# One mean-square product on all partitions, and half 1's residuals earlier, in a decoder trunk

## The diff under test

The first norm (m = 1) and the final one keep the old way. At the three boundaries between, one product of the squares with a 128 x 128 matrix of 1/1024 gives the mean square of all 288 columns on every partition; ScalarE takes the root of 288 columns into SBUF and VectorE the reciprocal in place; the diagonals and the spreading product are gone, and `normalise` reads the factor from SBUF. The product for half 1 stands after the seventh of eight channel blocks of the first pair of tiles, where the two old ones stood in the second pair. The residuals 10 and 11 of half 1 and their squares move into the normalising of half 0, and the two half splits of the weight block behind it.

```diff
--- before.py
+++ after.py
@@ -80,7 +80,7 @@
         BLK = sb("gate_w", [P, 2, KH, P])
         IDN = sb("ident", [P, P])
         ONE = sb("ones", [P, P])
-        AVG = sb("avg", [P, 1])
+        AVG = sb("avg", [P, P])
         EPST = sb("eps", [P, 1])
         STD = sb("std", [P, 6])
         RST = sb("rstd", [P, 6])
@@ -103,7 +103,7 @@
         SQ0 = [NS[:, 0:TOK], CUR[:, 0:TOK]]
         T1 = [wk(3)[:, 0:TOK], wk(5)[:, 0:TOK]]
         DIAG0 = WORK[:, 13 * PADW:13 * PADW + 6 * P].rearrange("p (i n) -> p i n", i=6)
-        DIAG = [wk(4)[:, 0:3 * P].rearrange("p (i n) -> p i n", i=3), wk(10)[:, 0:3 * P].rearrange("p (i n) -> p i n", i=3)]
+        RS = [wk(4)[:, 0:HALF], wk(10)[:, 0:HALF]]
         NSR = WORK[:, 7 * PADW:7 * PADW + 6 * P].rearrange("p (i n) -> p i n", i=6)
         FGB = WORK[:, 0:D]
         XROW = WORK[:, 0:6 * D].rearrange("p (a n) -> p a n", a=6)
@@ -153,9 +153,6 @@
 
         def stat_bank(h):
             return PS[:, B_R + h, 400:406]
-
-        def diag(m, h):
-            return DIAG0[:, 3 * h:3 * h + 3] if m == 1 else DIAG[h]
 
         def acc_of(m, h):
             return halves(ACC0 if m == 1 else ACC)[:, h]
@@ -433,15 +430,20 @@
 
                 pe.wait_ge(acc_ready, m * 2 + (h - 1))
                 for t0, w, c in half_tiles(h):
-                    last = T.matmul(stat_bank(h)[0:w, c:c + 1], acc_of(m, h)[:, t0:t0 + w], AVG[:],
+                    last = T.matmul(stat_bank(h)[0:w, c:c + 1], acc_of(m, h)[:, t0:t0 + w], AVG[:, 0:1],
                                     start=True, stop=True)
                 last.then_inc(stat_done, 1)
 
+            def norm_mean(m, h):
+
+                pe.wait_ge(acc_ready, m * 2 + (h - 1))
+                T.matmul(PS[:, B_R + h, 0:HALF], AVG[:], acc_of(m, h), start=True, stop=True).then_inc(stat_done, 1)
+
             def norm_spread(m, h):
 
-                pe.wait_ge(diag_ready, m * 2 + (h - 1))
+                pe.wait_ge(diag_ready, h + 1)
                 for t0, w, c in half_tiles(h):
-                    last = T.matmul(PS[:, B_R + h, t0:t0 + w], ONE[0:w, :], diag(m, h)[0:w, c - 3 * h, 0:w],
+                    last = T.matmul(PS[:, B_R + h, t0:t0 + w], ONE[0:w, :], DIAG0[0:w, c, 0:w],
                                     start=True, stop=True)
                 last.then_inc(rs_done, 1)
 
@@ -527,18 +529,14 @@
                     def after(h, i, k):
                         if (h, i, k) == (1, 0, KX - 3):
                             pe.wait_ge(*free)
-                            norm_stats(m, 0)
-                        if (h, i, k) == (1, 1, 2):
-                            norm_spread(m, 0)
+                            norm_mean(m, 0)
                     return after
 
                 def norm_in_quad(m):
 
                     def after(h, i, k):
-                        if (h, i, k) == (0, 2, 2):
-                            norm_stats(m, 1)
-                        if (h, i, k) == (0, 2, KX - 2):
-                            norm_spread(m, 1)
+                        if (h, i, k) == (0, 0, KX - 2):
+                            norm_mean(m, 1)
                     return after
 
                 between = norm_in_jobs(l * 2 + 2, (gate_read, l * 8 + 8))
@@ -632,6 +630,10 @@
                 A(STD[0:HS, 3 * h + 2:3 * h + 3], stat_bank(h)[0:HS, 3 * h + 2:3 * h + 3], ACT.Sqrt,
                   bias=EPST[0:HS, :]).then_inc(std_ready, 1)
 
+            def root_mean(m, h):
+                act.wait_ge(stat_done, m * 2 + (h - 1))
+                A(RS[h], PS[:, B_R + h, 0:HALF], ACT.Sqrt, bias=EPST[:]).then_inc(std_ready, 1)
+
             def square(e, i):
                 act.wait_ge(x_ready, e * 12 + (i + 1))
                 if i < 4:
@@ -660,20 +662,20 @@
                 m = e + 2
                 for i in range(4, 8):
                     square(e, i)
-                std(m, 0)
+                root_mean(m, 0)
                 square(e, 8)
                 norm_round(m, sh, 0, 0)
                 split(*split0)
                 square(e, 9)
                 norm_round(m, sh, 0, 1)
                 norm_round(m, sh, 0, 2)
+                square(e, 10)
+                norm_round(m, sh, 0, 3)
+                square(e, 11)
                 split_halves(*split1, part=0)
-                norm_round(m, sh, 0, 3)
                 split_halves(*split1, part=1)
-                square(e, 10)
-                square(e, 11)
                 between()
-                std(m, 1)
+                root_mean(m, 1)
                 for p in range(4):
                     norm_round(m, sh, 1, p)
 
@@ -922,10 +924,15 @@
                 c = 3 * h
                 dve.wait_ge(std_ready, m * 2 + (h - 1))
                 step(V.reciprocal(RST[:, c:c + 3], STD[:, c:c + 3]))
-                if m <= 2 * L:
-                    V.tensor_tensor(diag(m, h), IDN[:].rearrange("p (u n) -> p u n", u=1).broadcast_to([P, 3, P]),
+                if m == 1:
+                    V.tensor_tensor(DIAG0[:, c:c + 3], IDN[:].rearrange("p (u n) -> p u n", u=1).broadcast_to([P, 3, P]),
                                     RST[:, c:c + 3].rearrange("p (i u) -> p i u", u=1).broadcast_to([P, 3, P]),
                                     ALU.mult).then_inc(diag_ready, 1)
+
+            def inverse_root(m, h):
+
+                dve.wait_ge(std_ready, m * 2 + (h - 1))
+                step(V.reciprocal(RS[h], RS[h]))
 
             def seqs(t, p, h):
                 return t[:, 2 * p:2 * p + 2, 1 + h * HB:1 + (h + 1) * HB].rearrange("p k (b u) -> p k b u", u=1)\
@@ -934,12 +941,13 @@
             def normalise(m, sh, h, fill):
 
                 n = m * 8 - 8 + h * 4
-                rs = PS[:, B_R + h, 0:HALF].rearrange("p (u n) -> p u n", u=1).broadcast_to([P, 2, HALF])
+                rs = (PS[:, B_R + h, 0:HALF] if m == 1 else RS[h]).rearrange("p (u n) -> p u n", u=1).broadcast_to([P, 2, HALF])
 
                 def scaled(p):
                     V.tensor_tensor(halves(T1[p % 2]), k_pair(X, p, h), rs, ALU.mult).then_inc(t1_ready, 1)
                     dve.wait_ge(t1_ready, n + (p + 1))
-                dve.wait_ge(rs_done, max(m * 2 - 1 + h, 2))
+                if m == 1:
+                    dve.wait_ge(rs_done, 2)
                 scaled(0)
                 for p in range(5):
                     if p < 4:
@@ -995,7 +1003,10 @@
                     half_residual(l, e, t, c, i)
                     sum_square(e, i - 1)
                 sum_square(e, 7)
-                rstd(e + 2, 0)
+                if e < 2 * L - 1:
+                    inverse_root(e + 2, 0)
+                else:
+                    rstd(e + 2, 0)
                 half_residual(l, e, t, c, 8)
 
             def end_and_norm(l, e, t, c, split0, split1, sh):
@@ -1011,14 +1022,15 @@
                     if p == 2:
                         sum_square(e, 8)
                         sum_square(e, 9)
+                        half_residual(l, e, t, c, 10)
                     if p == 3:
-                        split_half(m, *split1, 0)
+                        half_residual(l, e, t, c, 11)
+                        sum_square(e, 10)
                 normalise(m, sh, 0, fill)
-                for i in (10, 11):
-                    half_residual(l, e, t, c, i)
-                    sum_square(e, i)
+                sum_square(e, 11)
+                split_half(m, *split1, 0)
                 split_half(m, *split1, 1)
-                rstd(m, 1)
+                inverse_root(m, 1)
                 normalise(m, sh, 1, lambda p: None)
 
             def conv3(out, row, w):
```

## The computation

```python
def rmsnorm(x, g):
    y = xf * lax.rsqrt(jnp.mean(xf * xf, axis=-1, keepdims=True) + EPS)
    return (y * g)

def layer(x, c, ...):
    hn = rmsnorm(x, norm1_g) * (1.0 + sc1) + sh1
    proj = hn @ w_in
    ...
    x = x + g1 * mix                      # mix = concat(lru_out, sc_out) @ w_out
    hn2 = rmsnorm(x, norm2_g) * (1.0 + sc2) + sh2
    u, v = jnp.split(hn2 @ ffn_w_up, 2, axis=-1)
    ...
    return x + g2 * ((jax.nn.gelu(uc) * v) @ ffn_w_down)
y = rmsnorm(x, final_g)                   # after the last layer
```

## Where the time went without the edit

| | |
|---|---|
| median of 3 runs | 1368.38 us (1364.75 to 1371.99) |
| profiled execution, its own time | 1364.83 us |
| its span in the trace | 1363.2 us |
| TensorE matmul busy | 1319.1 us (97%) |
| VectorE busy | 707.0 us (52%) |
| ScalarE busy | 474.4 us (35%) |
| chain that ended last, TensorE's share | 93% |

### Its profile

How to read it: one execution, slowest core, us unless ns; L and a number is a source line. 1 busy time by engine, 2 the same in 40 slices (tenths; PEclk the granted TensorE clock), 3 DMA queues, 4 the chain that set the end, 5 groups by cost and what they waited for, 6 DMA issues and landing times.

```text
span 1363.2 us, 23632 instructions
## 1 busy us (share of the span) xinstructions
PE 1319.1 (97%) x9727; PEld 1256.3 (92%) x9727; DVE 707.0 (52%) x1258; ACT 474.4 (35%) x629; POOL 47.5 (3%) x94
## 2 busy tenths in 40 slices
PE   5799999999999999999999999999999999999997
PEld 3688888889999999999998788999999999999997
DVE  2762673665445443445467158457544544344545
ACT  4523552353222321232344157335322222123331
POOL 3000000000000000000020000000000000000001
PEclk7799999999999999999999999999999999999999
DMA  9444566522222122122132645312222212212202
GB/s 332 169 152 159 195 206 213 174 75 80 78 93 93 62 93 93 63 92 92 63 127 78 219 167 201 124 63 85 86 78 93 92 62 93 93 63 92 92 32 95
DMA packets 108669, 157.10 MB, mean 115 GB/s; under 512 B 3543, under 2 KB 100792, under 8 KB 102453
## 3 DMA queue, kind: packets, MB, share of 16 engines
q1 hardware_dynamic: 101269, 112.56, 24.7%
q0 software_dynamic: 7168, 43.47, 9.2%
q10 hardware_dynamic: 160, 0.05, 0.0%
HBM read 153.08 MB, written 2.99 MB: 114 GB/s over the span
## 4 chain that ended last, share of the span: by engine, by line
PE 93%; DMA 3%; DVE 2%; ACT 1%; issue 1%; SPq 0%; DVEq 0%; POOLq 0%
PE ps L349 25%; PE ps L351 24%; PE ps L350 24%; PE ps L368 5%; PE ps L369 5%; PE ps L370 5%; PE ps L421 4%; DMA ada_w<-in_w_ada 2%; PE ps L521 1%; PE ps L444 1%; DMA work<-in_x_prompt 1%; DVE w_lo L869 1%; PE ps L436 0%; DMA work<-in_w_ada 0%; ACT w_hi L611 0%
## 5 line engine op out<-in xcount | busy, mean ns | idle before, releaser
L349 PE MATMUL ps<-norm_hi,w_hi 128*128 128x288 f32 x1792 | 533.2, 298 | 0.0
L350 PE MATMUL ps<-norm_lo,w_hi 128*128 128x288 f32 x1792 | 528.6, 295 | 0.0
L351 PE MATMUL ps<-norm_hi,w_lo 128*128 128x288 f32 x1792 | 526.8, 294 | 0.0
L349 PEld LDWEIGHTS ps<-norm_hi,w_hi 128*128 128x128 f32 x1792 | 335.8, 187 | 18.4 <-issue 16.8
L351 PEld LDWEIGHTS ps<-norm_hi,w_lo 128*128 128x128 f32 x1792 | 337.4, 188 | 0.0
L350 PEld LDWEIGHTS ps<-norm_lo,w_hi 128*128 128x128 f32 x1792 | 336.4, 188 | 0.0
L869 DVE TENSOR_TENSOR w_lo<-w_raw,w_hi 128x2048 fp32r<-128x2048 f32 x92 | 210.7, 2290 | 94.7 <-ACT w_hi L611 94.6
L611 ACT ACTIVATE w_hi<-w_raw 128x2048 fp32r<-128x2048 f32 x92 | 175.7, 1909 | 148.8 <-PE ps L351 137.3
L349 PE MATMUL ps<-mid_hi,w_hi 128*128 128x288 f32 x704 | 209.2, 297 | 0.0
L350 PE MATMUL ps<-mid_lo,w_hi 128*128 128x288 f32 x704 | 207.7, 295 | 0.0
L351 PE MATMUL ps<-mid_hi,w_lo 128*128 128x288 f32 x704 | 207.0, 294 | 0.0
(11 more groups left out here) (193 smaller groups left out, 1376.8 us busy)
## 6 DMA issues: line engine op xcount, KB each, us to landing
w_raw<-in_ffn_w_up SPq DMA_DIRECT2D x44, 1024.0 KB, 5.0
ada_w<-in_w_ada POOLq DMA_DIRECT2D x40, 1024.0 KB, 5.2
w_raw<-in_w_in SPq DMA_DIRECT2D x20, 1024.0 KB, 5.1
w_raw<-in_ffn_w_down SPq DMA_DIRECT2D x16, 1024.0 KB, 5.1
w_raw<-in_w_out SPq DMA_DIRECT2D x8, 1024.0 KB, 5.5
w_raw<-in_ffn_w_down SPq DMA_DIRECT2D x8, 768.0 KB, 4.3
work<-in_w_ada SPq DMA_DIRECT2D x4, 1024.0 KB, 11.7
work<-in_x_prompt SPq DMA_DIRECT2D x4, 512.0 KB, 5.2
```

Of the source, the lines that this page charges most:

```text
L349: T.matmul(out, WH[:, r, k, c:c + P], xh[:, k, h, :], start=start, stop=False)
L350: T.matmul(out, WH[:, r, k, c:c + P], xl[:, k, h, :], start=False, stop=False)
L351: last = T.matmul(out, WL[:, r, k, c:c + P], xh[:, k, h, :], start=False, stop=stop)
```

## Timing with the edit

New time over old: 0.9908, so faster.

The changed kernel takes 1355.68 us (median of four runs, 1355.46 to 1356.66), the kernel before 1368.45 us (1364.75 to 1371.99): 12.8 us less. The ratio is 0.9908, with a 95% interval of 0.9882 to 0.9935. A boundary is where one sub-layer ends and the next begins: its last four output tiles and the first four of the next product.

What follows compares the result with a forecast made beforehand. The prediction took TensorE, busy 97% of the span, to bound the kernel. Waits of 7.5 us plus products of 5.1, less 1.5 given back, were put at about 11 to 13 us, giving 1356 us, range 1349 to 1362.

Steps and rivals of the forecast that it cites:

- The gains: At the three changed boundaries: 7.5 us of TensorE waits removed and 5.1 us of its products saved.
- the loss: At the three boundaries, later pairs made slower than TensorE takes them: 1.5 us given back in all.
- TensorE bounds the kernel, and nothing behind the boundaries takes the gain back: Whole span: TensorE busy 97%; at boundaries only its idle time and extra products count; behind them it is fed.
- Most of the 2.5 us wait before half 1 goes: Start of half 1, each boundary: mean asked four channel blocks earlier, ready near 285.1 us, TensorE arriving near 286 to 287.
- the line of waits: TensorE's waits for a normalised half's low part: 11.0 us in four, 3.5 in the unchanged first norm, 7.5 at boundaries.
- The new product costs 0.6 us and saves 0.85 per half: TensorE's norm products: 0.6 us replaces statistics of 0.58 and spreading of 0.87, saving 0.85 us six times, 5.1 us.
- the bound: New product on TensorE: streams 288 f32 columns as the spreading did, so at most 0.87 us.
- The reciprocal of 288 columns, 1.8 us from 3 and 8 columns: VectorE's chain: 176 ns for 3 columns and 204 ns for 8 make 5.6 ns a column, estimated 1.8 us.
- Later pairs of half 1 give back 0.5 us a boundary: After half 1 starts: later pairs, made a little slower than TensorE takes them, may give back 0.5 us.
- its way to a slower kernel: VectorE's chain at both halves: reciprocal about 6 us, TensorE waits 4 us more per boundary, about 1372 us; slower 0.04.
- The other side: Strongest case against: a reciprocal of say 6 us delays both halves, giving about 1372 us; chance of slower 0.04.

## Review

### Why the prediction was right, and where its terms were off

The change replaced two groups of small TensorE products per half (statistics, then spreading through diagonals) by one product with a 1/1024 matrix and a root and reciprocal of 288 columns, and moved the residuals, squares and product of half 1 forward. (The columns are worked in two halves of 288, half 0 and half 1; at a boundary between sub-layers TensorE makes four tiles for half 0, then for half 1, and VectorE normalises each half before.) The forecast was 1356 us with a range of 1349 to 1362; measured were 1355.68 us, against 1368.45 before. That it came so close is in part luck. The gains were put too low by 5.3 us (waits 7.5 instead of 10.8, products 5.1 instead of 7.1) and the loss too low by 2.8 (1.5 instead of 4.3). The forecast's own terms add up to 11.1 us, the low end of its 11 to 13, while its 1356 us takes 12.4.

**What decided the time.** TensorE no longer stands idle before half 1 at the three boundaries, and it spends less on the norm's products. With the new order alone, all old products kept, the kernel took 1356.8 us against 1367.11 before on the same chip, and the boundaries shrank by 9.0 us. With the new product alone, in the old order, it took 1362.76 us, and they shrank by 5.2. With both they shrank by 13.6. The order is the larger part. At each boundary the kernel before waited 2.50 us at the start of half 1; the kernel after does not wait there.

**TensorE bounds the kernel, and nothing behind the boundaries takes the gain back.** Right in the main: the stretch between the first and the second boundary took 372.6 us before and 372.7 after. But the stretch from the second to the third took 158.8 and 160.1, with 1.2 us more of waits for modulation weights from DMA, and the one behind the third 412.0 and 412.7. Whether these 2.0 us come from the change is not shown: with the order alone the same two stretches took 157.9 and 411.9.

**Most of the 2.5 us wait before half 1 goes.** Right, and more: the wait is gone at all three boundaries. At the first, half 1's first pair of channel blocks was ready at 286.4 us and TensorE reached it at 287.3. The wait was also worth more than the 7.5 us in the line of waits. Rows of the kernel before at the first boundary:

```profile
287.36 0.29 PE L370 MATMUL ps<-norm_hi,w_lo 128*128 128x288 f32 x1
290.15 0.41 PE L368 MATMUL ps<-norm_hi,w_hi 128*128 128x288 f32 x1 [2.50 <-DVE norm_lo L879]
290.39 0.30 PE L369 MATMUL ps<-norm_lo,w_hi 128*128 128x288 f32 x1
```

The starts show 2.79 us for a step of 0.13 us and a slow second step of 0.24, and then 0.15 us each at the next two pairs, with slow second steps again: about 3.3 us per boundary. At the third, the granted clock then fell to 0.66 over five microseconds, and that boundary is 1.0 us longer than the second. In sum about 10.8 us.

**The new product costs 0.6 us and saves 0.85 per half.** Right in sign, small in size. By the starts of the matmuls it costs 0.49 us, the slow restart behind it included; what it replaces cost 0.58 + 0.87 us and twice 0.11 us more for the slow restart behind it, 1.67 us. That is 1.18 us per half and 7.1 us over six, where the forecast had 5.1. It stayed under the price of the spreading, as the bound said. The Trainium skill, "FP8 and Floating Point Precision", TensorE Precision Notes, counts true FP32 as four passes through the array; the trace is in keeping with that, with 0.49 us for 288 f32 columns against 0.13 us for a reduced-precision product of as many, though 0.22 of the 0.49 us come as a slow step behind the next product's start, and the rows do not part the passes from a restart.

**The reciprocal of 288 columns, 1.8 us from 3 and 8 columns.** Close: the six reciprocals took 1944 to 1955 ns. The instructions of that line:

```profile
L935 DVE RECIPROCAL work<-work x6: 1944/1950/1955, 262.1 to 922.7; 128x288 f32<-128x288 f32 x6
```

Against the 176 ns of 3 columns that is 6.2 ns a column, where a product of 576 columns on the same engine takes 0.75 us, 1.3 ns a column. The Trainium skill, "VectorE: DVE Perf Modes", "Walkthrough: the 8-slice pipeline in each mode", describes it as an iterative divide with a repeat count of 8; the trace agrees in kind, as a column costs nearly five times that of a product; the count itself it does not show.

**Later pairs of half 1 give back 0.5 us a boundary.** This step failed, in place and in size. What came back lies nearly all in half 0, for the most part at the third and fourth pair of channel blocks at boundaries 2 and 3: 1.9 us at each with the short gaps and slow steps. Half 1's later pairs gave back 0.24 us at each of the two. That is 4.3 us in all instead of 1.5. The forecast put the reciprocal into half 1's chain, which had slack, and its sum left out half 0's, which it named only in its way to a slower kernel; there VectorE now carries a 1.95 us reciprocal and residual 10 and TensorE arrives 1.2 us earlier. With the reciprocal cut to 3 columns (the norm left out) the long waits were gone and the boundaries 2.8 us shorter; the other 1.5 us stayed, with the residuals still in half 0's way. The first boundary has none of it. There products of the next modulation, 1 us each, stand between TensorE's tiles, and TensorE starts on half 0 13.2 us after half 0's mean, where it is 10.9 at the second; that this gives VectorE the time is likely, but no run took those products away.

The sum as it turned out: 7.1 us of products, 10.8 us of waits and what follows them, less 4.3 us given back, 13.6 us, as the boundaries show. The medians show 12.8; they hold the stretches outside the boundaries too, and the profiled run of the kernel before lies 3.6 us under its median, so 13.6 and 12.8 need not have come as close as this.

**The other side.** A reciprocal of some 6 us that would have held up both halves was the forecast's way to a slower kernel; at 1.95 us it fitted into half 1's slack and held up half 0, together with residual 10, by most of the 4.3 us that were given back.

What stays open: why the kernel before spreads over 7 us in its unprofiled runs and the kernel after over 1.2. A lower clock after some waits and not after others would do it, and the clock on record points that way. Of thirteen runs of the kernel before, the eight of 1366.1 to 1367.2 us had a mean granted clock of 0.985 to 0.987, and the five of 1369.7 to 1371.4 us one of 0.982 to 0.984. At which waits it fell in them is not shown.

### What to carry to other kernels

When work moves off one path, follow the queue it moves to for every stage that shares it: this change cleared the wait of half 1 and made one in half 0, on an engine that is only half busy over the span. Price an interruption of a full TensorE by the starts around it, restart included, and not by busy times. And read the boundary, not the span: the order alone (10.3 us less by medians) and the whole change (12.8) could be told apart only there, as the rest of the kernel moves by microseconds from run to run.

### What the runs showed of the hardware

A wait of about 2 us can cost more than itself. After 2.06 us idle, TensorE's granted clock fell for several microseconds to the lower of its two levels, 1.2 instead of 2.4 GHz, with 0.66 as the mean of five, in two of the three boundaries of the kernel with the product alone; after 2.50 us it did so at one of three in the kernel before. Each time the lower level cost some 1.0 to 1.6 us more than the wait. With the whole change and the reciprocal cut to 3 columns the granted clock fell to 0.82 and 0.84, as means of 744 to 749 and 749 to 754 us, after 2.06 us of waiting for a DMA. What decides it is not shown: the three waits of 2.50 us in the kernel before were alike, and one was followed by it. In the kernel after, whose longest wait at a boundary is 1.19 us, the clock stayed at 1.00 over the boundaries.
